# The sample token as column 1025 of three matmuls per chunk, and its row products in four column groups

### What does this kernel compute?

```python
q, k, v, qi, wi, ki, za, u, vb, zb, ga, gb = split(rmsnorm(x) @ w_in)   # 2048 wide input
o_a = sparse_attention(q, k, v, qi, wi, ki)   # indexer scores, top 256 keys, softmax
u, vn = gelu(u), layernorm(gelu(vb))
o_b = u * (tril(W_s) @ vn + b)                # per chunk of 128 positions
y_a = (o_a * silu(za)) @ w_proj_a
y_b = (o_b * silu(zb)) @ w_proj_b
mix = sigmoid(ga) * y_a + sigmoid(gb) * y_b
y = rmsnorm(x + mix @ w_out)
```

### What does the change do?

The sample token's column is stored right behind the 1024 own tokens, in the normalised input, the queries and both branch inputs, so those buffers have rows of 1026 columns. In the query, index query, z_a, gate and branch units a chunk is now three matmuls of 352, 352 and 321 columns into three banks, and the last holds the sample. Phase 2 alternates between two sets of three banks, where index units had three pairs. Gates have one set of banks (0, 1, 2) and branch units another (3, 4, 5). The evictions go by thirds. The units u and z_b keep their form. The head-weight unit takes the three matmuls and keeps its row product. The sample's row products (with the k, v, index key weights and with the v weights of the gating branch) are cut into four column groups of the array, 160 and 256 columns wide, where one output row used to be made 512 columns at a time.

```diff
+HW = TOK + 2
+SPL = (0, 352, 704, TOK + 1)
...
-    hsT = smb[:, 0:16]
+    hsT = hT3[:, :, TOK]
+    qTs_bf = qT3[:, :, TOK]
+    oazTs = oaT3[:, :, TOK]
+    obzTs = obT3[:, :, TOK]
...
-    def pair2(n):
-        return 2 * (n % 3) if n <= QI_LAST else 2 * ((n + 1) % 2)
+    def banks2(n):
+        return (0, 1, 2) if n % 2 == 0 else (3, 4, 5)
...
         for c in range(16):
-            pe.matmul(ps[2][0:1, 0:512], lhsT=hsT[:, c:c + 1], rhs=Wk3[:, c, 0:512], start=(c == 0), stop=(c == 15))
-            ins = pe.matmul(ps[3][0:1, 0:128], lhsT=hsT[:, c:c + 1], rhs=Wk3[:, c, 512:640], start=(c == 0), stop=(c == 15))
+            for g in range(4):
+                ins = pe.matmul(ps[2][32 * g:32 * g + 32, 0:160], lhsT=hsP[:, c:c + 32], rhs=Wk3[:, c, 160 * g:160 * g + 160],
+                                start=(c == 0), stop=(c == 15))
...
+        def thirds(banks, w_c, src_c, first, last):
+            for t in range(3):
+                ins = pe.matmul(ps[banks[t]][:, 0:SPL[t + 1] - SPL[t]], lhsT=w_c, rhs=src_c[:, SPL[t]:SPL[t + 1]], start=first, stop=last)
+            return ins
...
-                for hf in range(2):
-                    pe.matmul(ps[pa + hf][:, 0:512], lhsT=w3[:, c, :], rhs=hT3[:, c, hf * 512:(hf + 1) * 512], start=(c == 0), stop=(c == 15))
-                    ins = pe.matmul(ps[6][:, scol:scol + 1], lhsT=w3[:, c, :], rhs=hsT[:, c:c + 1], start=(c == 0), stop=(c == 15))
+                ins = thirds(banks, w3[:, c, :], hT3[:, c, :], c == 0, c == 15)
...
-            if n >= 3:
-                was = n - 3 if n <= QI_LAST else W_UNIT if n == QI_LAST + 1 else n - 2
+            if n >= 2:
+                if n - 2 != W_UNIT:
+                    pe.wait_ge(proj_act.sem, proj_act.at(n - 2))
+                pe.wait_ge(proj_dve.sem, proj_dve.at(n - 2))
...
+            if f >= tail_unit:
+                ins = thirds(banks, w3[:, c, :], hT3[:, c, :], c == 0, c == 15)
...
-        for hf in range(2):
-            for c in range(16):
-                ins = pe.matmul(ps[2 + hf][0:1, 0:512], lhsT=hsT[:, c:c + 1], rhs=wv3[:, c, hf * 512:(hf + 1) * 512], start=(c == 0), stop=(c == 15))
+        for c in range(16):
+            for g in range(4):
+                ins = pe.matmul(ps[2][32 * g:32 * g + 32, 0:256], lhsT=hsP[:, c:c + 32], rhs=wv3[:, c, g * 256:(g + 1) * 256],
+                                start=(c == 0), stop=(c == 15))
...
-            if m >= 2:
-                pe.wait_ge(proj_act.sem, proj_act.at(n - 2))
+            if m >= 1:
+                pe.wait_ge(proj_act.sem, proj_act.at(n - 1))
...
-            proj(wbuf4, n, 2 * br, (48 if br == 0 else 64) + cb)
+            proj(wbuf4, n, (0, 1, 2))
...
             for c in range(8):
-                for hf in range(2):
-                    pe.matmul(ps[4 + hf][:, 0:512], lhsT=w3[:, c, :], rhs=src3[:, c, hf * 512:(hf + 1) * 512], start=(c == 0), stop=(c == 7))
-                ins = pe.matmul(ps[7][:, scol:scol + 1], lhsT=w3[:, c, :], rhs=srhs[:, c:c + 1], start=(c == 0), stop=(c == 7))
+                ins = thirds((3, 4, 5), w3[:, c, :], src3[:, c, :], c == 0, c == 7)
...
-            act.activation(out=gt[:, 0:512], in_=ps[2 * br][:, 0:512], func=AF.Sigmoid)
-            act.activation(out=gt[:, 512:1024], in_=ps[2 * br + 1][:, 0:512], func=AF.Sigmoid).then_inc(proj_act.sem, proj_act.up(n))
-        act.activation(out=sm[:, 48:80], in_=ps[6][:, 48:80], func=AF.Sigmoid).then_inc(proj_act.sem, proj_act.up("sm_g"))
+            for t in range(3):
+                ins = act.activation(out=gt[:, SPL[t]:SPL[t + 1]], in_=ps[t][:, 0:SPL[t + 1] - SPL[t]], func=AF.Sigmoid)
+            ins.then_inc(proj_act.sem, proj_act.up(n))
...
-            for hf in range(2):
-                ins = dve.tensor_tensor(out=gt[:, hf * 512:(hf + 1) * 512], in0=ps[4 + hf][:, 0:512], in1=gt[:, hf * 512:(hf + 1) * 512], op=ALU.mult)
+            for t in range(3):
+                part = slice(SPL[t], SPL[t + 1])
+                ins = dve.tensor_tensor(out=gt[:, part], in0=ps[3 + t][:, 0:SPL[t + 1] - SPL[t]], in1=gt[:, part], op=ALU.mult)
```

More of the change, by code:

```diff
@@ L175, in emit @@
     v_all = buf(24, 32 * 2 * 130 * 2)
-    qT = buf(40.5, 16 * KB)
-    qiT = buf(56.5, 32 * KB)
-    hT_own = buf(88.5, 32 * KB)
+    qT = buf(40.375, 8 * HW * 2)
+    qiT = buf(56.4375, 32 * KB)
+    hT_own = buf(88.4375, 16 * HW * 2)
     mixT = buf(120.5, 32 * KB)
@@ L288, in emit @@
     uT = buf(0, 16 * KB)
[L289 to L292, removed]
+    obT = buf(16, 8 * HW * 2)
+    gvb = buf(32.0625, 4 * KB, F32)
+    vnb = [buf(36.0625 + i * 2, 2 * KB) for i in range(2)]
+    wvbuf = buf(56.4375, 32 * KB)
     wv3 = v3(wvbuf, 16)
@@ L308, in emit @@
     obT3 = v3(obT, 8)
+    obzTs = obT3[:, :, TOK]
     vns = ftmp2[0:1, :]
-    wo = [[buf(off + 4 * q4, 4 * KB) for q4 in range(4)] for off in (0, 56.5, 72.5)]
-    wo.insert(1, [buf(off, 4 * KB) for off in (32, 36, 180.5, 40.5)])
+    wo = [[buf(off + 4 * q4, 4 * KB) for q4 in range(4)] for off in (0, 56.4375, 72.4375)]
+    wo.insert(1, [buf(off, 4 * KB) for off in (32.0625, 36.0625, 180.5, 40.5)])
     x5 = [buf(152.5 + i * 8, 8 * KB, F32) for i in range(2)]
@@ L524, in pool_program @@
         pool.memset(smb[:, 75:80], 0.0)
+        pool.memset(smb[:, 48:56], 0.0)
+        pool.memset(hsP[:, 16:48], 0.0)
         pool.memset(ones_row, 1.0)
@@ L822, in sample_step @@
                 for a in range(2):
-                    ins = pe.transpose(out=psb[4][:, a * 128:(a + 1) * 128], in_=AB[:, a, 0:128], identity=ident)
+                    ins = pe.transpose(out=psb[6][:, a * 128:(a + 1) * 128], in_=AB[:, a, 0:128], identity=ident)
                 ins.then_inc(smp_pe.sem, smp_pe.up("ABT"))
@@ L834, in sample_step, with proj @@
                 pe.wait_ge(smp_dve.sem, smp_dve.at("cntb"))
-                pe.matmul(ps[4][:, 0:2], lhsT=stri, rhs=cntb[:, 0:2], start=True, stop=True)
-                pe.matmul(ps[4][:, 2:4], lhsT=ones_b, rhs=cntb[:, 2:4], start=True, stop=True).then_inc(smp_pe.sem, smp_pe.up("offs"))
+                pe.matmul(ps[6][:, 0:2], lhsT=stri, rhs=cntb[:, 0:2], start=True, stop=True)
+                pe.matmul(ps[6][:, 2:4], lhsT=ones_b, rhs=cntb[:, 2:4], start=True, stop=True).then_inc(smp_pe.sem, smp_pe.up("offs"))
             for pos in range(oh_in2(s), oh_in2(s + 1)):
                 compact(pos)
-        def proj(bufs, n, pa, scol, side=None):
+        def thirds(banks, w_c, src_c, first, last):
+            for t in range(3):
+                ins = pe.matmul(ps[banks[t]][:, 0:SPL[t + 1] - SPL[t]], lhsT=w_c, rhs=src_c[:, SPL[t]:SPL[t + 1]], start=first, stop=last)
+            return ins
+        def proj(bufs, n, banks, side=None, row=False):
             w3 = v3(bufs[n % 3], 16)
@@ L844, in proj @@
             for c in range(16):
-                for hf in range(2):
-                    pe.matmul(ps[pa + hf][:, 0:512], lhsT=w3[:, c, :], rhs=hT3[:, c, hf * 512:(hf + 1) * 512], start=(c == 0), stop=(c == 15))
-                if scol is None:
+                ins = thirds(banks, w3[:, c, :], hT3[:, c, :], c == 0, c == 15)
+                if row:
                     if c == 0:
                         pe.wait_ge(smp_act.sem, smp_act.at("kn"))
-                    ins = pe.matmul(ps[7][0:1, 32:48], lhsT=hsT[:, c:c + 1], rhs=w3[:, c, 0:128:8], start=(c == 0), stop=(c == 15))
-                elif n != QI_LAST + 1 or c > 4:
-                    ins = pe.matmul(ps[6][:, scol:scol + 1], lhsT=w3[:, c, :], rhs=hsT[:, c:c + 1], start=(c == 0), stop=(c == 15))
[L854 to L858, removed]
+                    ins = pe.matmul(ps[7][0:1, 32:48], lhsT=hT3[:, c, TOK:TOK + 1], rhs=w3[:, c, 0:128:8], start=(c == 0), stop=(c == 15))
                 if c == 15:
@@ L867, in pe_program @@
         for n in range(len(units2)):
-            if n >= 3:
-                was = n - 3 if n <= QI_LAST else W_UNIT if n == QI_LAST + 1 else n - 2
[L871 to L874, removed]
+            if n >= 2:
+                if n - 2 != W_UNIT:
+                    pe.wait_ge(proj_act.sem, proj_act.at(n - 2))
+                pe.wait_ge(proj_dve.sem, proj_dve.at(n - 2))
+            proj(wbuf2, n, banks2(n), sample_step, row=(n == W_UNIT))
         def idx_scores(i, kg, j):
@@ L917, in fill_step @@
                     pe.wait_ge(fill_act.sem, fill_act.at((f - 2, 1)))
+                if f == tail_unit + 1:
+                    pe.wait_ge(att_dve.sem, att_dve.at((OWN - 2, 0, "c")))
+            if f >= tail_unit:
+                ins = thirds(banks, w3[:, c, :], hT3[:, c, :], c == 0, c == 15)
+                if c == 15:
+                    ins.then_inc(proj_pe.sem, proj_pe.up(n))
+                return
             for hf in range(2):
-                if c == 0 and 1 <= f < tail_unit and not early_unit <= f < early_unit + EARLY:
+                if c == 0 and f >= 1 and not early_unit <= f < early_unit + EARLY:
                     pe.wait_ge(fill_act.sem, fill_act.at((f - 1, hf)))
```

(86 more changed lines are left out.)

61 lines of the change are left out of this document (25 added, 36 removed).

### What does the profiler show before the change?

How to read it: one execution, slowest core, us unless ns; L and a number is a source line. 1 busy time by engine, 2 the same in 40 slices (tenths; PEclk the granted TensorE clock), 3 DMA queues, 4 the chain that set the end, 5 groups by cost and what they waited for, 6 DMA issues and landing times.

```text
span 1661.0 us, 29703 instructions; the slowest of 8 cores (1647.5 to 1661.0 us)
## 1 busy us (share of the span) xinstructions
PE 1531.8 (92%) x10786; PEld 754.8 (45%) x10786; DVE 866.9 (52%) x1472; ACT 762.6 (46%) x1159; POOL 157.6 (9%) x313
## 2 busy tenths in 40 slices
PE   4999998999988788898989999999899999999997
PEld 2666644444533343434344355454444444444443
DVE  3877710015777888786968779516611111111334
ACT  3766612200067798898989883373211110111112
POOL 1222321000010000000000000101011111110000
PEclk9999999999999899999999999999999999999999
DMA  8999537533132111110120213953156664433443
GB/s 192 279 259 252 168 71 101 90 64 64 28 64 45 20 21 20 21 20 20 20 39 8 52 21 58 159 144 86 32 102 121 127 122 82 68 67 57 156 157 119
DMA packets 41534, 149.30 MB, mean 90 GB/s; under 512 B 5657, under 2 KB 6188, under 8 KB 35119
## 3 DMA queue, kind: packets, MB, share of 16 engines
q0 software_dynamic: 28032, 89.68, 29.1%
q1 hardware_dynamic: 13362, 57.72, 11.4%
HBM read 192.97 MB, written 25.18 MB: 131 GB/s over the span
## 4 chain that ended last, share of the span: by engine, by line
PE 79%; DVE 7%; ACT 5%; issue 4%; DMA 4%; POOL 1%; DVEq 0%; ACTq 0%; POOLq 0%; SPq 0%
PE psall L846 23%; PE psall L921 10%; PE psall L1132 7%; PE psall L710 7%; PE psall L886 6%; PE psall L1145 6%; DVE arena L1726 4%; PE psall L1072 3%; PE psall L1012 3%; PE psall L995 3%; PE psall L996 3%; PE psall L902 2%; DMA arena<-pool_ki,arena 2%; ACT arena L1260 2%; PE psall L711 2%
## 5 line engine op out<-in xcount | busy, mean ns | idle before, releaser
L846 PE MATMUL psall<-arena 128*128 128x512 bf16 x1824 | 444.8, 380 | 1.7 <-DVE arena L1500 1.2
L1726 DVE TENSOR_SCALAR_CACHE_REDUCE arena<-arena 128x512 uint8<-128x512 f32 (+7 forms) x128 | 334.3, 2612 | 14.2
L1260 ACT ACTIVATE arena<-psall 128x1024 bf16<-128x1024 f32 x288 | 281.7, 1027 | 39.4 <-PE psall L886 38.9
L921 PE MATMUL psall<-arena 128*128 128x512 bf16 x768 | 207.4, 382 | 0.0
L886 PE MATMUL psall<-arena 128*128 128x512 bf16 x576 | 176.0, 390 | 28.3 <-ACT arena L1260 25.8
L1873 DVE TENSOR_TENSOR arena<-psall,arena 128x512 f32<-128x512 f32 x64 | 41.3, 686 | 281.1 <-PE psall L1133 281.1
L1277 ACT ACTIVATE arena<-psall 128x512 bf16<-128x512 f32 x288 | 169.2, 597 | 23.6 <-PE psall L996 7.3
L1369 ACT ACTIVATE arena<-psall 128x512 f32<-128x512 f32 x32 | 19.2, 599 | 304.9 <-PE psall L853 304.9
L846 PEld LDWEIGHTS psall<-arena 128*128 128x128 bf16 x1824 | 115.5, 97 | 94.4 <-issue 3.3
L710 PE MATMUL psall<-arena 128*128 128x512 bf16 x512 | 144.9, 383 | 11.0 <-ACT arena L1199 7.2
L853 PE MATMUL psall<-arena 128*128 128x1 bf16 x891 | 147.7, 166 | 0.0
(11 more groups left out here) (300 smaller groups left out, 1737.3 us busy)
## 6 DMA issues: line engine op xcount, KB each, us to landing
arena<-x_all SPq DMA_DIRECT2D x40, 1024.0 KB, 8.1
arena<-wfm POOLq DMA_DIRECT2D x80, 512.0 KB, 6.0
arena<-wout POOLq DMA_DIRECT2D x16, 512.0 KB, 7.1
y_own<-arena POOLq DMA_DIRECT2D x8, 1024.0 KB, 4.5
spill<-arena SPq DMA_DIRECT2D x24, 256.0 KB, 5.5
arena<-spill SPq DMA_DIRECT2D x3, 2048.0 KB, 16.2
knew<-arena POOLq DMA_DIRECT2D x32, 128.0 KB, 5.3
vnew<-arena POOLq DMA_DIRECT2D x32, 128.0 KB, 6.7
```

The costliest lines, as they stand in the source:

```text
L846: pe.matmul(ps[pa + hf][:, 0:512], lhsT=w3[:, c, :], rhs=hT3[:, c, hf * 512:(hf + 1) * 512], start=(c == 0), stop=(c == 15))
L921: pe.matmul(ps[banks[hf]][:, 0:512], lhsT=w3[:, c, :], rhs=hT3[:, c, hf * 512:(hf + 1) * 512], start=(c == 0), stop=(c == 15))
L1260: act.activation(out=Rb[n % 4], in_=psall[:, pa * 512:(pa + 2) * 512], func=AF.Relu).then_inc(idx_act.sem, idx_act.up(n))
L1726: v = done(dve.tensor_scalar(out=jnk3[:, 0:span], in0=accs[i % 2][:, 0:span], scalar1=TC[:, k:k + 1], scalar2=None, op0=ALU.is_ge, op1=ALU ...
```

### What were the times without the change?

| what | value |
|---|---|
| time, median of 3 runs | 1658.71 us |
| the profiled execution: span of its slowest core | 1661.0 us |
| spans of the 8 cores in it | 1647.5 to 1661.0 us |
| PE (TensorE matmul) busy | 1531.8 us, 92% |
| DVE (VectorE) busy | 866.9 us, 52% |
| ACT (ScalarE) busy | 762.6 us, 46% |
| share of PE in the chain that ended last | 79% |
| the unit matmuls of phases 2 and 4, line 846 | 1824 of 512 columns |
| their single columns, line 853 | 891 of 1 column |

### What was predicted before the run?

TensorE was taken to bound the kernel, without a gap, where the change acts. Chunks 27 us, v row 5 us and k row 3 us make 35 us; less 3, 1 and 2 us leaves 29 us: 1630 us, range 1623 to 1641.

### Faster or slower?

Faster: a run takes 1.8% less time than it did.

The changed kernel takes 1630.56 us in the median (four executions, 1628.71 to 1630.89), beside 1658.71 us for the kernel before in the same comparison (three executions, 1657.96 to 1659.62). That is 28 us less. The ratio on record is 0.9819, 95% interval 0.9806 to 0.9832; the quotient of the two medians is 0.983.

What follows compares the result with a forecast made beforehand.

Steps and rivals of the forecast that it cites:

- 27 us for chunks that lose a separate one-column product: Query, index, z_a, gate and branch units: 1280 chunks at 435 ns save about 21 ns each, 27 us.
- 8 us for two row products in column groups: Sample's rows through the v and the k and v weights, in four column groups: 5 us and 3 us less.
- 6 us taken off for waits: Gain not reaching the end: 3 us at first query units, 1 us at z_a units, 2 us for evictions and waits.
- The sample's row through the v weights: 64 products of 256 columns in four column groups take some 2 us instead of 7.1: 5 us less.
- The row through the key weights: Sample's row through the k and v weights should lose 3 us.
- 3 us off for the first query units: They wait 8.5 us for gathered index keys and VectorE's sample search keeps pace: 3 us of gain lost.
- the 1 us taken off there: z_a units end near the moment the last selection is ready: 1 us of gain lost.
- The 2 us taken off for evictions: Extra evictions and new waits, with gates on one set of three banks: 2 us of gain lost.
- The strongest case against it: Narrow products each pay 25 ns above their columns: chunk 0.50 us, 45 ns more, kernel 1705 us; chance of slower 0.04.

### Why was the prediction right, and where its steps missed?

The forecast was 1630 us (range 1623 to 1641), made up of 27 us for chunks that lose a separate one-column product, 8 us for two row products in column groups, and 6 us taken off for waits. (A chunk is 128x128 weights against the 1024 own columns and the sample's.) The kernel took 1630.56 us, 28 us less than before. The direction, the mechanism and the total were right; two terms were too large, 27 us where some 20 were there and 6 us taken off where some 3 were lost, and the row products gave 9.5 us and not 8. That these nearly cancelled, so that the time came out within 1 us, is luck.

**The main cause: a product of a single column costs 27 ns.** In the kernel before, two products of 512 columns followed each other in 215 ns each, and the one-column product for the sample took 26.7 ns until the next start. Three products of 352, 352 and 321 columns take 440.5 ns instead of 456. With only the gate and branch units put back to 512, 512 and 1 columns the chunk there was 460 ns, their stage 354.9 us instead of 339.8, and the kernel 14.1 us slower. The Trainium skill, "TensorE: Matmul & The Clock Gate", section "Wait — 56ns, not 53.3ns?", gives a product N/2.4 ns plus about 2.5, and says that starts never come closer than about 25 ns however few the columns are. This case's traces agree for the kernel before: 215 ns for 512 columns, 56 ns for 129, 27 ns for one.

**The size of that term was wrong.** The forecast took 435 ns for the new chunk from the 512-column and 129-column rates, so 21 ns gained; it was 440.5 ns, so 15.7 ns gained, and 1280 chunks are worth 20 us and not 27. The missing 6 ns are the rows. The rows that hold the sample column were 1026 columns, 2052 bytes, apart, so three chunks of four begin off a multiple of 16 bytes, and those took 443 to 444 ns where every fourth took 432. With rows of 2064 bytes every chunk took 435 ns, the very figure of the forecast, and the gate and branch stage went from 339.8 to 336.1 us. Rates read from rows with aligned operands were carried to a layout that the same change had made unaligned. The Trainium skill, "SBUF — State Buffer", section "Specifications (TRN2)", gives SBUF lines of 16 bytes, with a penalty for each crossing to a new line. The 3 to 5 ns that each of the three narrower products lost off a multiple of 16 bytes agree with that in kind; that the first of two 512-column products lost nothing there (215 ns) and the second 3 to 5 ns does not follow from it, and no run here shows the mechanism itself.

**The two row products were right in kind and a little small.** The sample's row through the v weights went from 7.2 to 2.1 us, as forecast (5 us), and with it alone put back the kernel was 2.4 us slower by the medians and 4.1 by the means, while its stage took the full 5.1 us again. The row through the key weights went from 7.4 to 3.0 us, where 3 us were forecast: on most cores the old row ran partly at the lower of the two clock levels, with chunks of 0.53 us instead of 0.27. With that row alone put back its stage took 3.6 us more and the kernel, by the medians, 5.8 us more; by the mean of all cores it was 2.8 us.

**The deductions were too large, and not all for the reasons given.** The forecast took 3 us off for the first query units, which wait for gathered index keys and keep pace with VectorE. The wait for those keys did not grow on the slowest core: it was 8.5 us and is 5.3. Yet the index units gained only 0.7 us (143.5 to 142.8, median of the cores) where 275 shorter chunks were worth 4.3. The traces show where the rest went: at equal clock the gain is there. The four cores of the kernel before that spent no time at the lower clock level in these units took 140.4 to 142.7 us for them. In the kernels with the gate split and with the v row put back, whose code up to there is that of the changed kernel, three cores spent none, and they took 137.0 to 137.6 us. Each us at the lower level went with some 0.6 to 0.9 us more (straight lines through the cores of each trace; a wait may lie behind both, and the lines do not tell that apart), and the changed kernel's cores had 3.6 to 9.1 us of it (median 8.6) where the kernel before had a median of 1.7. In the two kernels just named, with the same code up to there, the median was 3.5 and 6.2 us, so the time at the lower level moves from one execution to the next, and why it does stays open. That the short row through the key weights causes it was tried, and putting that row back shortened the units by only 1.2 us. The z_a units gained 1.8 of 2.0 us, so the 1 us taken off there was hardly needed. The 2 us taken off for evictions were not needed either: in the gate and branch stage of the changed kernel PE waited for nothing, and the stage gained 12.3 us where 768 chunks at 15.7 ns make 12.1.

That the evictions fit is seen in the groups of the changed kernel. ScalarE's sigmoids and VectorE's multiplications of the gate and branch stage (busy us, mean ns of one | idle before):

```profile
L1385 ACT ACTIVATE arena<-psall 128x352 f32<-128x352 f32 x64 | 26.2, 460 | 291.0 <-PE psall L843 291.0
L1385 ACT ACTIVATE arena<-psall 128x321 f32<-128x321 f32 x32 | 14.3, 447 | 0.0
```

```profile
L1894 DVE TENSOR_TENSOR arena<-psall,arena 128x352 f32<-128x352 f32 x64 | 30.6, 520 | 265.2 <-PE psall L843 265.2
...
L1894 DVE TENSOR_TENSOR arena<-psall,arena 128x321 f32<-128x321 f32 x32 | 15.5, 484 | 0.0
```

Three sigmoids of some 0.46 us are about 1.4 us, and the branch products that follow a gate unit take 8 times 0.44, 3.5 us: the single set of gate banks is free again before the next gate unit wants it. Both engines are idle for over 260 us of the 340, waiting for PE.

**The strongest case against it did not come.** It said that each narrower product would pay 25 ns above its columns and make a chunk 500 ns. (By its own terms, 1280 chunks of 45 ns more less 8 us for the rows, it made the kernel some 1709 us and not 1705.) The 129-column products of attention, 56 ns each with weights of their own, had spoken against that, and the 352-column products confirm it: 149 ns when aligned, 146 of them for the columns at the 0.415 ns each that products of 129 and 512 columns differ by.

In sum, by the medians over the cores of one trace each: the merged chunks gave 16.8 us (12.3 in gates and branches, 2.0 in the query units, 1.8 in the z_a units, 0.7 in the index units), the row products 9.5 us, and the stages whose work was not meant to change 1.1 us net (the blocks 1.1 us, with 34 us at the lower clock level in the median core where it was 44). That is 27.4 of the 28 us; the blocks' part was not tested.

### What carries over to other kernels?

A product of one column costs 27 ns beside 0.42 ns for a column in a wide product, an estimated 60 columns' worth; products of 4 and of 16 columns started 25 ns apart in the kernel before. With the same weights the column is all but free when it is appended to the moving operand and the split evened out: three products of 352, 352 and 321 columns took 435 ns where two of 512 take 430. Count such products in dense stretches, where each one lies on the path. When a buffer's row is lengthened for that, lengthen it to a multiple of 16 bytes: 12 bytes a row more took a chunk from 440.5 to 435 ns. A row of output made with one column of the array in use wants to be cut into four column groups, which here made 7.2 us into 2.1.

### What did the runs show of the hardware?

- In chunks whose moving operand starts off a multiple of 16 bytes the products of 352 columns took 152 to 153 ns (148 to 149 on it) and those of 321 columns 139 (136 to 137). Of two products of 512 columns the first took 215 to 216 ns either way and the second 218 to 220 instead of 215 to 216, and a single column behind them 28 to 29 instead of 27 to 28. The starts 4, 8 and 12 bytes off cost alike. Why the first wide product pays nothing is open.
- Aligned chunks took 432 ns with unaligned ones around them and 435 ns among their own kind; why is open.
- In four column groups 64 products of 160 columns, each with weights of its own, started within 1.1 us where the clock was at its upper level (17 ns apart in the mean), and 64 of 256 within 1.7 us (26 ns apart): a quarter of the columns' time each. Starts in different column groups came as close as 2 to 5 ns. The distance of 27 ns that a single column needs when the whole array is used is no limit there. The Trainium skill, "TensorE: Matmul & The Clock Gate", section "Wait — 56ns, not 53.3ns?", gives 25 ns as the least distance of two starts; these starts of different column groups came closer, and here the measurement decides.
- In the index units a core that spent more time at the lower clock level took longer by 0.6 to 0.9 us for each us of it, and that time differed from 0 to 11 us between cores and executions of kernels that run the same instructions up to there.
